# Modulation rows in four column strips and through memory; expert rows fetched in one alternating order

**Profiler page.** One profiled execution on the slowest core, in us unless ns is written; L12 is line 12 of the kernel. 1 busy time (PEld: TensorE's weight loads), 2 busy tenths in 40 slices (PEclk: granted clock), 3 DMA queues, 4 the chain that ended last, 5 costly groups with the idle time before them and its releaser, 6 DMA issues.

```text
span 3764.5 us, 32037 instructions
## 1 busy us (share of the span) xinstructions
PE 2286.3 (61%) x9670; PEld 1559.1 (41%) x9670; DVE 2472.6 (66%) x3389; ACT 358.9 (10%) x831; POOL 1230.0 (33%) x751
## 2 busy tenths in 40 slices
PE   8999999999999999988889997500000000000000
PEld 1475555557888886446678636500000000000000
DVE  0135676766996123556620106989999999999998
ACT  0122222222000000003300101000000000000000
POOL 0000111111000001001200000068888887888884
PEclk9999999999999999999899999855555555555555
DMA  9434666667444442013234433479999999999997
GB/s 368 152 122 168 231 230 230 230 230 274 160 178 167 146 156 76 20 45 119 69 145 156 167 111 145 156 298 422 422 422 422 422 421 401 422 422 422 422 422 299
DMA packets 145975, 930.65 MB, mean 247 GB/s; under 512 B 35073, under 2 KB 35362, under 8 KB 38118
## 3 DMA queue, kind: packets, MB, share of 16 engines
q0 software_dynamic: 92352, 652.39, 42.6%
q1 hardware_dynamic: 53548, 277.34, 20.4%
HBM read 902.34 MB, written 27.33 MB: 247 GB/s over the span
## 4 chain that ended last, share of the span: by engine, by line
PE 47%; DVE 17%; issue 14%; POOL 13%; DMA 6%; DVEq 0%; POOLq 0%; ACT 0%; SPq 0%; ACTq 0%
PE bank L477 17%; PE bank L538 15%; POOL arena L1718 13%; PE bank L778 3%; DVE arena L1256 3%; DVE arena L1253 3%; DMA arena<-peer_v_in,arena 3%; PE bank L448 2%; DVE arena L1571 2%; DMA arena<-peer_u_in,arena 2%; PE bank L650 2%; DVE arena L1578 1%; PE bank L724 1%; DMA arena<-w_ada_in 1%; PE bank L680 1%
## 5 line engine op out<-in xcount | busy, mean ns | idle before, releaser
L477 PE MATMUL bank<-arena 128*128 128x256 f32 x4608 | 1006.9, 380 | 6.9 <-DVEq L1417 4.9
L477 PEld LDWEIGHTS bank<-arena 128*128 128x128 f32 x4608 | 875.5, 191 | 128.2 <-DVEq L1417 5.3
L1718 POOL DMA_INDIRECT arena<-peer_u_in,arena x256 | 533.4, 2084 | 693.8 <-DVE arena L1544 572.9
L1578 DVE SCALAR_TENSOR_TENSOR arena<-arena 128x2048 f32<-128x2048 f32 x256 | 602.0, 2352 | 36.7 <-DMA arena<-peer_v_in,arena 7.3
L1571 DVE CUSTOM_DVE_ANT_0 arena<-arena 128x2048 f32<-128x2048 f32 x256 | 586.9, 2293 | 45.8 <-DMA arena<-peer_u_in,arena 26.9
L1718 POOL DMA_INDIRECT arena<-peer_v_in,arena x256 | 546.4, 2134 | 99.7 <-issue 79.7
L538 PE MATMUL bank<-arena 128*128 128x512 f32 (+1 forms) x1536 | 556.3, 522 | 0.0
L538 PEld LDWEIGHTS bank<-arena 128*128 128x128 f32 x1536 | 290.7, 190 | 258.8 <-issue 241.8
L1179 DVE CUSTOM_DVE_ANT_0 arena<-arena 128x2048 f32<-128x2048 f32 x64 | 146.6, 2291 | 139.4 <-DMA arena<-w_ada_in 139.4
L1642 POOL DMA_DIRECT2D arena<-w_ada_in x64 | 34.4, 538 | 615.7 <-DVE arena L1179 423.2
L1281 DVE TENSOR_SCALAR arena<-arena 128x256 f32<-128x256 f32 (+1 forms) x48 | 16.9, 352 | 205.5 <-PE bank L618 135.5
(11 more groups left out here) (250 smaller groups left out, 2187.6 us busy)
## 6 DMA issues: line engine op xcount, KB each, us to landing
arena<-w_in_in SPq DMA_DIRECT2D x144, 1024.0 KB, 4.8
arena<-w_ada_in POOLq DMA_DIRECT2D x64, 1024.0 KB, 5.1
arena<-w_ada_in SPq DMA_DIRECT2D x16, 2048.0 KB, 10.2
arena<-w_branch_in SPq DMA_DIRECT2D x32, 1024.0 KB, 4.7
rec_scr<-arena POOLq DMA_DIRECT2D x16, 1024.0 KB, 4.6
arena<-rec_scr POOLq DMA_DIRECT2D x16, 1024.0 KB, 7.5
arena<-w_out_in SPq DMA_DIRECT2D x8, 2048.0 KB, 8.7
arena<-w_q_in SPq DMA_DIRECT2D x16, 1024.0 KB, 4.8
```

The costliest lines, as they stand in the source:

```text
L477: m = mm(bank[b][:, 0:SEQ], wring[:, slot, k, :], src[:, k, 0:SEQ], start=(k == 0), stop=(k == KT - 1))
L1578: stt(y_acc[:, t, :], ring[:, e % 8, :], coef[:, e:e + 1], y_acc[:, t, :], ALU.mult, ALU.add).then_inc(sem("ring_used"), 1)
L1718: pool.indirect_dma_start(ring[:, e % 8, :], None, a[table], bass.IndirectOffsetOnAxis(ap=ids[:, e:e + 1].bitcast(U32), axis=0)).then_inc( ...
```

**Starting point.**

| what | value |
|---|---|
| profiled execution, its own time | 3766.11 us |
| its span in the trace | 3764.5 us |
| VectorE busy over the span | 2472.6 us (66%) |
| TensorE busy over the span | 2286.3 us (61%) |
| GpSimd busy over the span | 1230.0 us (33%) |
| dots: 256 on VectorE, 128x2048 | 586.9 us, 2293 ns each |
| weighted sums: 256 on VectorE, 128x2048 | 602.0 us, 2352 ns each |
| DMA over the span | 930.65 MB, mean 247 GB/s |

**Task.**

```python
mod = silu(c) @ w_ada + b_ada              # and the same for c_ctx
sh1, sc1, g1, sh2, sc2, g2 = split(mod, 6) # 2048 each
h = x * (1 + sc1) + sh1
...                                        # two token-mixing branches, merged
x = layer_norm(ALPHA * x + g1 * mix)
h2 = x * (1 + sc2) + sh2
# retrieval: 8 heads, two halves of 128 sub-keys, 16 of 128*128 experts for each head
q = (h2 @ wq).reshape(t, 8, 2, 128)
s = einsum('thpd,hpkd->thpk', q, subkeys)
top_s, top_i = top_k(s, 16)
cand_s = top_s[:, :, 0, :, None] + top_s[:, :, 1, None, :]
best_s, best_j = top_k(cand_s, 16)         # -> idx (t, 128), gate = softmax(best_s)
act = gelu(einsum('tkd,td->tk', u_tab[idx], h2))
y = einsum('tk,tkd->td', gate * act, v_tab[idx])
out = layer_norm(ALPHA * x + g2 * y)
```

**Change tried.**

- First modulation section: the condition vector, two columns per block, becomes a 32-column stationary operand with zeros; the eight blocks of a slot go to four column strips of one bank in turn, and the strips are summed by the matmul that turns the row into columns. The bias is added to the columns.
- The columns of the other modulation values are transposed once by TensorE during the heads' stage, written to memory, and read back as rows broadcast over the partitions; the ones-matmuls go.
- Retrieval: one fixed order of fetches, dots of group g and sums of group g-1 alternating row by row, a group being one head of one token tile. The picks are made for one token tile and two heads at a time, lists and pairs apart, and stand between the dots at set places. The odd rows of the sums (but for five of the first group) go to TensorE, as a product with a diagonal matrix that ScalarE makes. Seven ring buffers, nine from fetch 48 on.

```diff
@@ TensorE, first modulation section
-                            m = mm(bank[w][0:2, :], cond[:, half * 8 + k, :], ada_ring[:, s, k, :],
-                                   start=(half == 0 and k == 0), stop=(half == 1 and k == 7))
+                            j = k % 4
+                            m = mm(bank[w][32 * j:32 * j + 32, :], cond_wide[:, half * 8 + k, :], ada_ring[:, s, k, :],
+                                   start=(half == 0 and k < 4), stop=(half == 1 and k >= 4))
...
-                        m = mm(bank[2][:, 4 * e + 2 * w:4 * e + 2 * w + 2], ada_row[0:2, i, w, e * P:(e + 1) * P],
-                               const("ident")[0:2, 0:2], start=True, stop=True)
+                        m = mm(bank[2][:, 4 * e + 2 * w:4 * e + 2 * w + 2], ada_row[:, i, w, e * P:(e + 1) * P],
+                               const("strip"), start=True, stop=True)
@@ the other modulation values
+            nc.tensor.transpose(bank[4][0:4 * KT, 0:P], adac, const("ident")).then_inc(sem("mod_turned"), 1)
...
+            pool.dma_start(mod_scr, mod_rows[0:4 * KT]).then_inc(sem("mod_out"), 16)
...
+            for m in range(3):
+                sp.dma_start(mods[:, m, :], mod_row(m)).then_inc(sem("res_in"), 16)
...
-                    mm(bank[4 + j][:, :], const("ones"), mods.rearrange("p s n -> p (s n)")[:, bass.ds(i * D + j * N1, N1)],
-                       start=True, stop=True).then_inc(sem("mods_mm"), 1)
@@ order of the fetches and the ring
+        ring = [area(at, D) for at in (HT0 + 4096, HT0 + 6144, R0, R0 + 2048, R0 + 16384, R0 + 18432, R0 + 26624,
+                                       WR0 + D, WR0 + 3 * D)]
+        RING, LATE = 7, 48
+        for g_ in range(2 * PH + 1):
+            for e_ in range(TOPK):
+                if g_ < 2 * PH:
+                    fetches.append(("u", g_, e_))
+                if g_:
+                    fetches.append(("v", g_ - 1, e_))
+        def on_pe(kind, g, e):
+            return kind == "v" and e % 2 == 1 and (g > 0 or e > 8)
@@ TensorE, sums
+            for d, r in enumerate(pe_rows):
...
+                for j in range(4):
+                    m = mm(bank[4 * t + j][:, :], diag[:, d % 8, :], ring[buffer[n]][:, j * N1:(j + 1) * N1],
+                           start=(d == 0 or d == last_pe[0] + 1), stop=(d in last_pe))
+                m.then_inc(sem("row_pe"), 1)
@@ ScalarE
+            q_evac(0)
             exps(0)
+            q_evac(1)
             exps(1)
+            gelus(0)
+            q_evac(2)
+            q_evac(3)
+            for g in range(1, 2 * PH):
+                diags(g - 1)
...
+                gelus(g)
@@ VectorE
-            for g in range(0, KT, 4):
-                dve.wait_ge(sem("sc_copied"), 1 + g + 4)
-                if g == KT - 4:
-                    dve.sem_inc(sem("ring_used"), 7)
-                    set_idx(0, 0, idx_u, "idxu_set")
...
-                with dve.Fori(1, PH) as b:
-                    both(t, b)
...
+            def residual_sum(t):
...
+                for j in range(4):
+                    at = slice(j * N1, (j + 1) * N1)
+                    m = tt(y_acc[t][:, at], bank[4 * t + j][:, :], y_acc[t][:, at], ALU.add)
...
+            between = {(0, 8): lambda: pick_lists(1), (0, 12): lambda: pick_pairs(1),
+                       (PH + 1, 4): lambda: residual_sum(0), (PH + 1, 10): lambda: residual_norm(0)}
+            for p in range(2, PH):
+                between[2 * p - 3, 6 if p != 6 else 13] = lambda p=p: pick_lists(p)
+                between[2 * p - 3, 12 if p != 6 else 15] = lambda p=p: pick_pairs(p)
+            pick_lists(0)
+            pick_pairs(0)
+            for g in range(2 * PH + 1):
+                for e in range(TOPK):
+                    if (g, e) in between:
+                        between[g, e]()
+                    if g < 2 * PH:
+                        dot_row(g, e)
+                    if g:
+                        if e == 0:
+                            make_coef(g - 1)
+                        if not on_pe("v", g - 1, e):
+                            add_row(g - 1, e)
@@ GpSimd
+            for n, (kind, g, e) in enumerate(fetches):
+                if kind == "u" and e == 0 and g % 2 == 0:
+                    pool.wait_ge(sem("idx_set"), g // 2 + 1)
+                if before[n] is not None:
+                    pool.wait_ge(sem(used_by[before[n]][0]), used_by[before[n]][1])
+                elif n >= LATE:
+                    pool.wait_ge(sem("q_proj"), 4 + 16)
...
+                pool.indirect_dma_start(ring[buffer[n]], None, a["peer_" + kind],
+                                        bass.IndirectOffsetOnAxis(ap=idx[:, g // PH, at:at + 1].bitcast(U32), axis=0)
+                                        ).then_inc(row_in(n)[0], 16)
```

More of the change, by code:

```diff
@@ L90, in constant_table @@
     put("not_first", p > 0)
+    put("strip", p % 32 == np.arange(2)[None, :])
     return t
@@ L148, in build @@
         cond = area(52600, KT, 2)
+        cond_wide = area(R0 + 16384, KT, 32)
+        bada = area(R0 + 16896, KT, 2)
         adac = area(52640, 64)
@@ L239, in build @@
         hid2 = area(3220, SEQ)
-        mods = area(R0 + 16384, 4, D)
+        mod_scr = dram("mod_scr", 4 * KT, P)
+        mod_rows = area(52484, P)
+        mods = area(R0 + 16384, 3, D)
         SC0 = R0 + 16384
@@ L265, in build @@
         h2T = area(HT0, KT, SEQ)
+        ln2 = area(HT0, 2, D)
         subk = area(R0 + 24576, KT, NKEYS)
-        q_sb = area(R0 + 26624, 4, SEQ)
+        gain2 = area(R0 + 24576, D)
+        q_sb = area(128, 4, SEQ)
+        junk = area(1152, D)
         sc = area(R0 + 4096, 2, KT * NKEYS).rearrange("p t (c n) -> p t c n", c=KT)
@@ L291, in build @@
[L291 to L295, removed]
+        esum = area(K0 + 256, 2)
+        dots = area(K0 + 260, 2, TOPK)
+        gelu = area(K0 + 292, 2, TOPK)
+        coef = area(K0 + 324, 2, TOPK)
+        i0 = area(K0 + 400, SLOTS)
+        i1 = area(K0 + 528, SLOTS)
+        tf = area(K0 + 1264, 2, KT * TOPK).rearrange("p t (c n) -> p t c n", c=KT)
@@ new lines, in on_pe @@
+        def on_pe(kind, g, e):
+            return kind == "v" and e % 2 == 1 and (g > 0 or e > 8)
+        n_of = {r_: n_ for n_, r_ in enumerate(fetches)}
+        used_by, buffer, fills, before = [], [], [], []
+        counts, held, queue = {"row_dve": 0, "row_pe": 0}, {}, list(range(RING))
+        for n_, r_ in enumerate(fetches):
+            who = "row_pe" if on_pe(*r_) else "row_dve"
+            counts[who] += 1
+            used_by.append((who, counts[who]))
+            if n_ == LATE:
+                queue = list(range(RING, len(ring))) + queue
+            s_ = queue.pop(0)
+            queue.append(s_)
+            buffer.append(s_)
+            before.append(held.get(s_))
+            held[s_] = n_
+            fills.append(1 + sum(1 for b_ in buffer[:-1] if b_ == s_))
@@ L297, in build, with row_in @@
+        def row_in(n):
+            return sem(f"row_in{buffer[n]}"), 16 * fills[n]
+        pe_rows = [r_ for r_ in fetches if on_pe(*r_)]
+        diag_at = {r_: n_ for n_, r_ in enumerate(pe_rows)}
+        last_pe = [max(diag_at[r_] for r_ in pe_rows if r_[1] // PH == t_) for t_ in range(2)]
         block = ctx.enter_context(nc.Block())
@@ L759, in _ @@
                     wide(s, s, (zsT, yhT)[s % 2]).then_inc(sem("br_proj"), 1)
[L761 to L764, removed]
-                    mm(bank[4 + j][:, :], const("ones"), mods.rearrange("p s n -> p (s n)")[:, bass.ds(i * D + j * N1, N1)],
-                       start=True, stop=True).then_inc(sem("mods_mm"), 1)
-            pe.wait_ge(sem("mods_done"), 4 + 16)
             pe.sem_inc(sem("wo_used"), 2)
@@ L803, in _ @@
                     m.then_inc(sem("sc_ready"), 1)
+            for d, r in enumerate(pe_rows):
+                n, t = n_of[r], r[1] // PH
+                pe.wait_ge(sem("diag_done"), d + 1)
+                pe.wait_ge(*row_in(n))
+                if d == 0:
+                    pe.wait_ge(sem("sc_copied"), 1 + 16)
+                for j in range(4):
+                    m = mm(bank[4 * t + j][:, :], diag[:, d % 8, :], ring[buffer[n]][:, j * N1:(j + 1) * N1],
+                           start=(d == 0 or d == last_pe[0] + 1), stop=(d in last_pe))
+                m.then_inc(sem("row_pe"), 1)
         @block.scalar
@@ L903, in _ @@
             copy_k(H - 1)
+            act.wait_ge(sem("mod_turned"), 1)
+            af(mod_rows[0:4 * KT], bank[4][0:4 * KT, 0:P], ACT.Copy).then_inc(sem("mod_copied"), 1)
             act.wait_ge(sem("gram_used"), 1 + 4 * H)
@@ L968, in _ @@
                     af(o_ss, o_ss, ACT.Sqrt, bias=eps6[:, 0:1], scale=1.0 / DK).then_inc(sem("o_ss"), 1)
[L969 to L974, removed]
             for t in range(2):
@@ L984, in _, with q_evac @@
                        ).then_inc(sem("h2T_done"), 1)
-            with act.Fori(0, 4) as i:
+            def q_evac(i):
                 for s in range(4):
@@ L1000, in deviation, with gelus, diags @@
```

(195 more changed lines are left out.)

107 lines of the change are left out of this document (49 added, 58 removed).

**Estimate beforehand.** The full DMA engines bound the end: first gather at about 2296 us, 1260 us of gathers, 15 us query weights and 17 us gaps, last issue about 3588 us, then 32 and 12 us: 3632 us, range 3605 to 3685 us.

**After the run.** Run time went down by 3.4%.

The changed kernel takes 3638.82 us, the median of 4 runs (3637.51 to 3642.57), against 3766.34 us for the kernel before (4 runs). The ratio is 0.9662, with a 95% interval of 0.9646 to 0.9679: 127.5 us less. The profiled execution has a span of 3636.0 us, 128.5 us less than the span before.

A forecast was written before the change was run, and what follows sets the result against it.

The forecast's parts named there:

- What bounds the end: Expert rows, 2600 to 3700 us: DMA engines full at 418 GB/s; the stream's start, fullness and what lies behind it count.
- The strips, put at 25 us earlier: First modulation section: matmul bound before; with four strips side by side the loads bound it, gaining 25 us.
- The ones-matmuls that spread the modulation rows, put at 14 us: In front of the output projection: removing these 13.9 us of matmuls moves the first gather 14 us earlier.
- The first gather, put at 2296 us: Start of the expert-row stream: about 2335 us after one tile's choice for two heads, about 2296 us with both earlier gains.
- The pace, put at 2.46 us for one gather: Expert-row stream: (3732.1 - 2492.1)/504 = 2.46 us per gather, so 512 gathers take 1260 us.
- Other traffic 15 us and gaps 17 us: During the stream: query weights sharing the engines add 15 us; picks halting VectorE add 17 us, most in the first two groups.
- What lies behind the last issue, put at 44 us: After the last gather's issue: 32 us as today, plus about 12 us for reading TensorE sums back and slow matmuls.
- Issue to issue: First gather about 2296 us to last issue about 3588 us: 1260 us of gathers, 15 us query weights, 17 us gaps.
- The way to the other side: VectorE falls behind, 10 us pauses in 16 groups, strips give nothing: near 3800 us; held unlikely, slower 0.03.

**Why the prediction held.**

**The main cause.** The kernel's last third is a stream of 512 gathered rows of 1.049 MB each, and the DMA engines move it at 418 to 422 GB/s in both kernels, so 512 x 2.485 us = 1272 us are fixed. What the change moved is when that stream starts: the first gather leaves at 2290 us. Before, 16 gathers had left, from 2414 us on, when the steady stream began at 2492 us; at 2.485 us each, that stream stood as if it had begun at 2452 us, 162 us later than now. Of these 162 us, 24 net went to a longer way from the first issue to the last (other traffic and gaps) and 10 to a longer end behind the last issue. That leaves 128 us, the difference of the two spans.

Runs confirm it. With all picks put back ahead of the first gather, and all else as changed, the kernel took 3717.69 us, 79 us more; with the column strips alone undone 3671.72 us, 33 us more; the ones-matmuls gave 13.5 us by the two traces. Together that is 125.5 of the 127.5 us measured, if the three add, which no run tested by undoing them at once. The alternating order of the fetches was not undone by itself either, so its own share is not shown.

The Trainium skill, "DMA: Bandwidth & Descriptors", section Specifications, gives 435 GB/s as the ceiling of the fabric and about 358 GB/s as one core's share of the memory. This case's stream runs at 422 GB/s: it is not held to the second figure, and at 97% of the first the trace agrees that there was little to win in its rate.

Point by point:

- *What bounds the end.* The forecast was that the full DMA engines set it and that start, fullness and tail of the stream are all that counts. That held: VectorE waited 223.5 us for the rows of its dots and TensorE 488.2 us for those of its products.
- *The strips, put at 25 us earlier.* They gave 32 us by the traces, and undoing them alone cost 33 us. A slot of eight blocks went from 6.91 us (27.63/4, a group of 64 records at 75.22 us before) to 1.92 us, 3.6 times as fast, both at the full clock, and the loads took over: the DMA share is 1.01 at 423 GB/s from 13 to 110 us. The Trainium skill, "TensorE: Matmul & The Clock Gate", section Measured speedup vs the span model, has 2.38 for three column tiles and no row for four. The 3.6 of four strips here agrees in direction.
- *The ones-matmuls that spread the modulation rows, put at 14 us.* Their removal gave 13.5 us.
- *The first gather, put at 2296 us.* 2290 us: the picks for one pair of heads took 17.2 us from the first scores (2272.80 us), against 16 forecast, and the strips gave more.
- *The pace, put at 2.46 us for one gather.* This is the step that was mis-sized most. It divided the steady stretch of the kernel before by 504 gathers, taking the eight at 2455 us for the first; eight had left at 2414 us. With 496 it is 2.50 us, and by the rate 2.485 us, some 13 us more over 512 rows.
- *Other traffic 15 us and gaps 17 us.* The window from first gather to last use holds 413 GB/s x 1325 us = 547 MB, 10 MB more than the rows: 24 us, which the query weights (12 of their 16 loads are issued from 2250 to 2330 us) and the 3 MB of rows for the last residual account for. That leaves 1325 - 1272 - 24 = 29 us of gaps, with the last product in them. The first 160 us, most of them with seven buffers, hold about a third (397 against 422 GB/s there), where most of the gaps was forecast. Both terms were too low. Nine buffers covered four of the five later picks: from 2480 to 3060 us and from 3120 to 3570 us the rate is 422 GB/s with four picks in these stretches. With seven buffers throughout, the stream is 20 us longer. The fifth cost some 7 us, the largest gap in the stretch with nine buffers; it alone has its two halves only two dots and a sum apart. GpSimd then waited 10.55 us for VectorE before a gather at 3102.34 us, and from 3100 to 3120 us the rate was 265 GB/s. No run moves this pick, so its cost is read from the trace alone.
- *What lies behind the last issue, put at 44 us: 32 us as before, and 12 us for reading TensorE's sums back and for matmuls at half the clock.* It took 42.6 us (3592.43 plus 0.94, to 3636.0 us), but not for those reasons alone. Reading back took 2.48 us. The matmuls were not slow: the last product took 3.67 us at a granted clock of 1.00, 1.3 us more than a sum on VectorE. The other 6 us are a later landing. The last product starts 18 us after the end of its row's issue; before, the last sum started some 12 us after it, and the median from issue to landing of a `peer_v` row rose from 11.4 to 16.4 us. That this term came out close is partly luck.
- *Issue to issue*, then, 1292 us were forecast and 1303.4 us measured; the earlier start took 6 us of that back, and with the shorter end the sum came out 4 us under the span (6.8 us under the median time). Two small misses of opposite sign made the forecast look closer than its terms were.
- *The way to the other side*, VectorE falling behind the ring with 160 us of pauses, which was to end near 3800 us with the start kept at 2455 us. That sum does not add up: from 2455 us the forecast's own terms (1260, 15, 160 and 44 us) give 3934 us, and 3800 us goes with a start at 2321 us. VectorE did not fall behind, but only because half of the sums left VectorE: with them back, all else as changed, the kernel took 3714.45 us, with VectorE busy for 1313 of 1402 us and the rate down to 391 GB/s. The early start, which puts picks, dots and sums into one stretch, and TensorE's share of the sums are not two gains that add: without either one some 76 to 79 us of the change are gone.

**What to carry to other kernels.**

When the last stage is a transfer at full rate, no engine's work in it is worth shortening while each stays under the transfer's own time; look for what holds the transfer's first byte, and cut the work ahead of it to the least that the first request needs. The work that is thus pushed into the stream must fit beside what is already there: add up each engine's time over the stream, and move some off the one that would pass the transfer's time. Spread what halts the engine that frees the buffers: with nine buffers, only the pick with its two halves close together left a gap in the full stream here. Count the requests of a stream from its first one when a pace is taken from a trace: a ring fills early, and eight requests of some 500 counted wrongly cost a per cent here.

**What the runs showed of the hardware that was not expected.**

TensorE works at both of its clock levels in the stream. In the same run, one row's product took 6.32 us late in the stream, at a mean granted clock of 0.58, and another 3.67 us in the last group, at 1.00 (timeline, matmuls alone):

```profile
3560.78 6.32 PE L865 MATMUL bank<-arena 128*128 128x512 f32 x8 [3.77 <-DMA arena<-peer_v_in,arena]
...
3571.68 9.43 PE L865 MATMUL bank<-arena 128*128 128x512 f32 x16 [4.58 <-ACT arena L1079]
3581.61 3.67 PE L865 MATMUL bank<-arena 128*128 128x512 f32 x8 [0.51 <-DMA arena<-peer_v_in,arena]
```

From 3510 to 3570 us, with one product every fourth gather, TensorE was busy for 34 of 60 us and the mean granted clock was 0.74, between the two levels of 1.2 and 2.4 GHz; then two products ran back to back for 9.43 us, and from 3582 to 3615 us, with a product every second gather, the clock stood at 1.00, 2.4 GHz. With the clock low a product held its ring buffer for 6.3 us in place of 3.7 us; what that cost in time no run here tells.

A gather's issue on GpSimd takes 0.94 us in many rows of the changed kernel and about 2.1 us in others; in the kernel before, most took 2.13 to 2.19 us. The rate was 422 GB/s in the steady stretches of both kernels, so the longer issue is not what paces the stream.
